# Adaptive-norm product moved from the out-projection into the first stage of a two-block kernel

### What does this kernel compute?

```python
def second_block(x, c, w_ada, b_ada, ...):
    c_act = jax.nn.silu(c)                          # c: (1, 1024)
    ada = c_act @ w_ada[l] + b_ada[l]               # w_ada: 1024 x 3072
    shift, scale, gate = jnp.split(ada, 3, axis=-1)
    h = rms_norm_2(x) * (1.0 + scale) + shift       # x: result of first_block
    ...
    x = x + gate * y

def first_block(x, ...):
    h = rms_norm(x, norm_mix_pre);  proj = h @ w_in          # 20 tiles of 128 columns
    attn = sliding_window_sink_attention(q, k, v, rel_bias, sinks)
    rw = rwkv7_time_mix(...)
    mix = concatenate([attn, rw]) @ w_out                     # the out-projection, 8 tiles
    x = x + rms_norm(mix);  x = x + rms_norm(conv_gated_ffn(rms_norm(x)))
```

### What does the change do?

The silu, the 24 loads, the 24 products and the 24 matmuls move into the first stage. Ring and accumulators lie where projections 10 to 16 are written later. ScalarE issues the first four loads while it prepares `x`, two ahead of the first norm's root, and the other 18 between the write of the bias table and the wait for it. VectorE makes four products ahead of the reciprocal and the other 20 between its evictions of projections 1 to 4. TensorE makes the sums after the first attention scores.

```diff
-        ada_w = at("ada_w", [P, ADA_RING, T], 38)
-        ada_acc = at("ada_acc", [P, 3, T], 46)
+        ada_w = at("ada_w", [P, ADA_RING, T], 32)
+        ada_acc = at("ada_acc", [P, 3, T], 36)
...
             turn(raw_v[:, :], 4)
             scores(0, 0, first=True)
+            pe.wait_ge(S("ada_acc"), ADA_N)
+            for j in range(ADA_N):
+                last = mm(ps[:, 6, j:j + 1], ada_acc[:, j // KT, (j % KT) * P:(j % KT + 1) * P], sm["one"],
+                          start=True, stop=True)
+            last.then_inc(once("ada_mm")[0], 1)
             fill_shift()
...
+                if b == 0:
+                    pe.wait_ge(*once("ada_done"))
                 values(b)
...
             norm_sum(1)
+            norm_sum(2)
             pe.wait_ge(S("gemm_evac"), G_FFN)
-            pe.wait_ge(S("ada_acc"), ADA_N)
-            for j in range(ADA_N):
-                last = mm(ps[:, 0, j:j + 1], ada_acc[:, j // KT, (j % KT) * P:(j % KT + 1) * P], sm["one"],
-                          start=True, stop=True)
-            last.then_inc(once("ada_mm")[0], 1)
-            norm_sum(2)
-            pe.wait_ge(*once("ada_done"))
...
             act.wait_ge(S("par_in"), 16)
+            fn(sm["silu_c"], par("c"), ACT.Silu).then_inc(once("c_silu")[0], 1)
             for k in range(KT):
...
                 fn(sq_a[:, k % 2, :], x_in[:, k, :], ACT.Square).then_inc(S("norm_sq"), 1)
+                if 3 <= k < 3 + ADA_RING:
+                    ada_load(k - 3)
+            for n in range(ADA_RING, ADA_RING + 2):
+                ada_load(n)
             root(0)
             act.wait_ge(*once("bias_cp"))
             act.dma_start(bias_dram, bias_row[0:8, :].unsqueeze(1).to_broadcast([8, P, 384])).then_inc(S("bias_out"), 16)
+            for n in range(ADA_RING + 2, ADA_N):
+                ada_load(n)
             act.wait_ge(S("bias_out"), 16)
             act.dma_start(bias[:, :, :], bass.AP(bias_dram.tensor, 127, [[383, P], [P * 384, 8], [1, 2 * P]]))\
...
-            act.wait_ge(S("cst_in"), 16)
-            fn(sm["silu_c"], par("c"), ACT.Silu).then_inc(once("c_silu")[0], 1)
             def y1_tile(k):
                 g = G_OUT + k
-                for n in range(3 * k + 3 if k else 0, min(3 * k + 6, ADA_N)):
-                    ada_load(n)
...
             vcopy(bias_row[0:8, :], ps[0:8, 6, 0:384]).then_inc(once("bias_cp")[0], 1)
+            dve.wait_ge(*once("c_silu"))
+            for n in range(4):
+                modulation(n)
             dve.wait_ge(S("norm_root"), 1)
             reciprocal(rs0[:, :], rs_of(0)).then_inc(once("rs0_done")[0], 1)
...
+            modulations = {1: range(4, 6), 2: range(6, 12), 3: range(12, 18), 4: range(18, 24)}
             for g in range(5):
                 scaled(g, proj[:, g, :], 6 if g == 2 else 2 * (g % 2))
+                for n in modulations.get(g, ()):
+                    modulation(n)
             scaled(5, raw_v[:, :], 2)
...
             taken(0)
             shift(0)
+            dve.wait_ge(*once("ada_mm"))
+            tt(sm["ada"], ps[:, 6, 0:24], par("b_ada"), ALU.add)
+            ts(sm["ada"][:, 8:16], sm["ada"][:, 8:16], 1.0, None, ALU.add).then_inc(once("ada_done")[0], 1)
             dve.wait_ge(*landed("bias_in"))
             logits(0, 0)
...
-            dve.wait_ge(*once("c_silu"))
             for j in range(4):
-                for n in range(6 * j, 6 * j + 6):
-                    modulation(n)
                 norm_pair(1, j)
...
             norm_pair(2, 3)
-            dve.wait_ge(*once("ada_mm"))
-            tt(sm["ada"], ps[:, 0, 0:24], par("b_ada"), ALU.add)
-            ts(sm["ada"][:, 8:16], sm["ada"][:, 8:16], 1.0, None, ALU.add).then_inc(once("ada_done")[0], 1)
             apply_all(2, 2, nrm_a, lambda k: x1[:, k, :], lambda k: par("g_ffn_pre", k, 1))
```

More of the change, by code:

```diff
@@ L80 @@
 ONCE = {
-    "dve_once": ("neg_row", "bias_cp", "rs0_done", "kinv", "gn_var", "ada_done", "lb_d", "hn_var"),
-    "act_once": ("kn_sqrt", "gn_rstd", "c_silu", "lb_e", "hn_rstd"),
+    "dve_once": ("neg_row", "bias_cp", "rs0_done", "ada_done", "kinv", "gn_var", "lb_d", "hn_var"),
+    "act_once": ("c_silu", "kn_sqrt", "gn_rstd", "lb_e", "hn_rstd"),
     "pe_once": ("bias_mm", "ada_mm"),
```

### Where does the old version spend its time?

The page is one execution under the profiler, slowest core; times in us unless marked ns, Lnnn a source line. Parts: engine busy times, 40 slices in busy tenths (PEclk is TensorE's granted clock), DMA queues, the critical chain, the costliest instruction groups (busy, mean ns, idle before and its releaser), DMA issues.

```text
span 2681.2 us, 45262 instructions
## 1 busy us (share of the span) xinstructions
PE 2522.6 (94%) x18270; PEld 2016.1 (75%) x18270; DVE 1190.4 (44%) x1577; ACT 688.1 (26%) x1035; POOL 872.4 (33%) x498
## 2 busy tenths in 40 slices
PE   8999789988879999999999999999989999989887
PEld 6777589976768888888888888877868777733576
DVE  4477766646473321332133123325450666534252
ACT  3233433331122210220022002212332222255521
POOL 3322000012303344333344333365654455400021
PEclk9999999999869999999999999998989999989798
DMA  4211000005311111111111111142311111220021
GB/s 146 69 32 40 21 3 5 4 18 190 124 71 47 47 47 47 47 54 48 47 47 47 47 53 49 47 141 102 128 61 40 48 48 48 75 79 0 1 89 69
DMA packets 44351, 155.97 MB, mean 58 GB/s; under 512 B 4264, under 2 KB 6568, under 8 KB 43688
## 3 DMA queue, kind: packets, MB, share of 16 engines
q1 hardware_dynamic: 26784, 97.53, 10.7%
q10 hardware_dynamic: 17416, 56.31, 5.9%
HBM read 133.37 MB, written 20.45 MB: 57 GB/s over the span
## 4 chain that ended last, share of the span: by engine, by line
PE 83%; DVE 9%; ACT 4%; issue 2%; DMA 1%; POOL 1%; DVEq 0%; ACTq 0%; POOLq 0%
PE ps L494 51%; PE ps L1021 5%; PE ps L599 5%; PE ps L1044 2%; DVE proj L114 2%; ACT ab L114 2%; PE ps L1121 2%; PE ps L763 1%; PE ps L773 1%; DVE x_lo L114 1%; PE ps L548 1%; PE ps L770 1%; DVE nrm_a L114 1%; DMA ada_w<-wada 1%; PE ps L1141 1%
## 5 line engine op out<-in xcount | busy, mean ns | idle before, releaser
L398 POOL TENSOR_TENSOR w_hi<-w_raw,small 128x1024 fp32r<-128x1024 f32 x178 | 339.6, 1908 | 1502.3 <-PE ps L494 1144.2
L494 PE MATMUL ps<-x_hi,w_hi 128*128 128x512 f32 x1600 | 512.9, 394 | 34.8 <-DVE x_lo L114 16.0
L494 PE MATMUL ps<-x_lo,w_hi 128*128 128x512 f32 x1600 | 508.8, 392 | 0.0
L494 PE MATMUL ps<-x_hi,w_lo 128*128 128x512 f32 x1600 | 508.3, 392 | 0.0
L401 POOL TENSOR_TENSOR w_lo<-w_raw,w_hi 128x1024 fp32r<-128x1024 f32 x178 | 438.5, 2463 | 14.0
L494 PEld LDWEIGHTS ps<-x_hi,w_hi 128*128 128x128 f32 x1600 | 301.4, 189 | 105.6 <-issue 18.7
L494 PEld LDWEIGHTS ps<-x_hi,w_lo 128*128 128x128 f32 x1600 | 303.0, 189 | 63.8
L494 PEld LDWEIGHTS ps<-x_lo,w_hi 128*128 128x128 f32 x1600 | 303.1, 189 | 63.1
L114 DVE SCALAR_TENSOR_TENSOR cv<-ps,cst,cv 128x1023 f32<-128x1023 f32 x64 | 82.1, 1282 | 258.0 <-ACT cv L114 252.7
L494 PE MATMUL ps<-f_hi,w_hi 128*128 128x512 f32 x512 | 170.1, 393 | 3.8 <-POOL w_lo L401 3.8
L494 PE MATMUL ps<-f_hi,w_lo 128*128 128x512 f32 x512 | 168.6, 390 | 0.0
(11 more groups left out here) (289 smaller groups left out, 3818.0 us busy)
## 6 DMA issues: line engine op xcount, KB each, us to landing
w_raw<-wall SPq DMA_DIRECT2D x178, 512.0 KB, 3.4
ada_w<-wada ACTq DMA_DIRECT2D x24, 512.0 KB, 4.7
fill_spill<-stage ACTq DMA_DIRECT2D x24, 256.0 KB, 2.0
x_in<-xT ACTq DMA_DIRECT2D x8, 512.0 KB, 8.6
x<-xT ACTq DMA_DIRECT2D x1, 4096.0 KB, 12.2
x_spill<-x ACTq DMA_DIRECT2D x1, 4096.0 KB, 11.0
x_in<-x_spill ACTq DMA_DIRECT2D x2, 2048.0 KB, 12.7
x_spill<-x ACTq DMA_DIRECT2D x2, 2048.0 KB, 8.2
```

Of the source, the lines that this page charges most:

```text
L398: nc.gpsimd.tensor_tensor(w_hi[:, u, :, :], w_raw[:, u, :, :], sm["one"].unsqueeze(2).to_broadcast([P, KT, P]), ALU.mult).then_inc(S("w_hi ...
L494: last = mm(ps[:, 2 * u + h, :], w[:, u, k, :], x[:, k, h * 512:(h + 1) * 512], start=(k == 0 and w is w_hi and x is hi), stop=(k == KT - ...
```

### How long did it take before?

| | |
|---|---|
| median of 3 runs | 2687.46 us (2681.26 to 2688.48) |
| the profiled execution, its own time | 2682.95 us |
| its span in the trace | 2681.2 us |
| TensorE busy | 2522.6 us (94%) |
| VectorE busy | 1190.4 us (44%) |
| ScalarE busy | 688.1 us (26%) |
| GpSimd busy | 872.4 us (33%) |
| HBM read | 133.37 MB |
| `ada_w` loads | 24 of 512 KB, issued on ScalarE's queue, 4.7 us median to landing |

### What was expected?

The prediction took TensorE to lead the path that sets the end, in the first stage and the out-projection, but for short waits. Gain about 16 us, loss about 21, sum 5 us more: 2692 us, range 2677 to 2706.

### What happened to the run time?

Run time went up by 0.74%.

| | before | after |
|---|---|---|
| median of 6 runs, us | 2684.15 (2681.21 to 2688.48) | 2704.36 (2701.1 to 2708.08) |
| ratio, 95% interval | | 1.0074 (1.0063 to 1.0085) |
| span of the profiled execution, us | 2681.2 | 2702.6 |

The change makes the kernel 0.74% slower, about 20 us; here the kernel before has six runs, three more than in its first table. Where the two traces part can be read from a few marks: the first scan after the attention (`cum` on VectorE) starts at 309.96 before and 346.53 after, 36.6 us late; the first matmul of the FFN starts at 793.53 and 816.70, 23.2 us late; the spans differ by 21.4 us. So the first stage loses about 37 us, the out-projection gives back 13.4, and little happens behind it.

A forecast was written before the change was run, and what follows sets the result against it.

The forecast's parts named there:

- the likeliest case: Whole kernel: 2692 us, 5 us more than before; within 0.3% was given chance 0.45.
- The loss of the first stage: First stage: late loads and products plus the sum's matmuls cost about 21 us.
- lateness of the turn of `v`: First stage: the sixth tile, the next piece and the turn of v follow some 16 us late.
- What the out-projection gives back: Out-projection and the norm's chain behind it: a gain of about 16 us.
- The wait for the eviction of `y1`: Out-projection: TensorE's one wait of 4.1 us, for an eviction that stands behind six ada loads, comes back.
- The norm's tail: After the out-projection's last tile: the norm's chain takes 9.6 us instead of 21.5, 11.9 less.
- Loads late behind the bias table: First stage, ScalarE's queue: loads 6 to 23 stand behind the table's 33 us write, none landing before about 80 us.
- Eighteen products at 1.5 us each, one behind the other: First stage, VectorE: products 6 to 23 take 27 us; projection 3's eviction ends near 91 us, products 12 to 23 near 109.
- The sum at 5.1 us: First stage: the sum's 24 matmuls hold TensorE for three times the 1.69 us of eight such matmuls, 5.1 us.
- a ring that delivers a block only every 2.6 us: First stage: loads share engines with weights, 18 products take 47 us, kernel ends at 2712 us; slower in all 0.40.
- loads that slip past the table: First stage: only the sum's 5.1 us remain against the gain, kernel near 2677 us; no chance of its own given.

### Why was the prediction partly right and partly wrong?

**The outcome and its cause.** The time, 2704.36 us, lies in the range of 2677 to 2706, close to its end; the likeliest case, 2692 us and no change over 0.3%, did not come true: the kernel became 0.74% slower, by some 20 us where 5 had been forecast. The out-projection had 15.6 us to give, which the kernel before without the ada product shows (2670.49 us against 2686.04). In the first stage the product cost some 34 us (2704.36 less 2670.49), since VectorE, which must also release TensorE's next tile, was given the products ahead of its evictions, and the products were late and slow. TensorE then waited 15.1 and 4.3 us and came back at half clock. The loss of the first stage was forecast at 21 us, and by the trace it is 37.9. Of the 16.8 us between them, 7.1 are lateness of the turn of `v`, TensorE's transposes that stand ahead of the first attention scores (23.05 us instead of 16), and 9.7 are the sum and the matmuls around it at the lower clock.

**What the out-projection gives back: 16 us forecast, 15.6 measured.** The sum came out right, in part by luck, for its two terms erred in opposite directions. The wait for the eviction of `y1` was put at 4.1 us; the whole stretch of tiles became 6.1 shorter (93.4 to 87.3), as behind that wait TensorE also ran at a granted clock of 0.60 for 4.3 us (650.7 to 655.0 us, before). The norm's tail was put at 9.6 us and is 13.9 (748.69 to 762.63): the forecast took it as the last square alone, as in the next norm, but the sums of this norm stand behind all the tiles in TensorE's order, so the chain goes from the first sum to the third pair, a square, the last eviction, another square and another pair before the last sum.

**Loads late behind the bias table: right in its effect, wrong in most of its cause.** The forecast was that loads 6 to 23 of the 24 blocks stand behind the slow write in ScalarE's queue and land from about 80 us on; load 6 landed at 81.6. But on SyncE's queue the first such load still took 21.6 us, and the kernel was only some 4 us faster, within the uncertainty. It is the write itself that holds the DMA engines: cut to a sixteenth of its bytes, with the loads left on ScalarE's queue, the loads landed in 4.6 us, the wait of 15.1 us went, and the kernel took 2691.11 us, some 13 less; the kernel before did not change by the same cut. The weight load of 19.4 us on SyncE's queue, in the trace of before, would have shown this.

The Trainium skill says on how many engines the write of 1.5 MB runs ("DMA: Bandwidth & Descriptors", section "Why a DMA increments its semaphore by 16 and not by 1"): on the largest number, up to 16, that divides the slowest dimension of both sides, which is 8 for this table. The measured 44.3% of 16 engines fits 8 of them nearly full. That alone does not make it slow: in the changed kernel all engines together moved up to 426 GB/s around the start of the write (47 to 57 us), and the write alone moved 49; why each of its engines moved so little no run here shows.

**Eighteen products at 1.5 us each, one behind the other: too short; this is the first step that failed.** The forecast ended products 12 to 23 near 109 us; they ended at 115.7. From the first of the eighteen at 81.6 us it took 34.1 us instead of 27: 28.6 in the products, 1.6 each, 2.7 in further waits for loads, and 2.5 in two evictions. So the mean price was only a little low, and the waits between were left out. But the mean hides two prices: 1.28 us for a product alone, and up to 3.24 for one that meets GpSimd's split, so the last six took 11.6 us together, longer than a tile's 10.9. With the short write, loads on time, each group of six again took 11.6 us or more, and TensorE waited 8.8 us for the last eviction. So even with prompt loads the stage has no room for six products ahead of each eviction. The trace of the kernel before would have shown this price too, in VectorE's timeline beside the out-projection:

```profile
658.95 11.59 DVE L114 SCALAR_TENSOR_TENSOR ada_acc<-ada_w,small,ada_acc 128x1024 f32<-128x1024 f32 x6 [0.33 <-DMA ada_w<-wada]
...
680.11 11.59 DVE L114 SCALAR_TENSOR_TENSOR ada_acc<-ada_w,small,ada_acc 128x1024 f32<-128x1024 f32 x6
```

**The sum at 5.1 us: half its price; the second step that failed.** The 24 matmuls took 10.33 us, about the price that they had in the kernel before, where the granted clock was 0.50 as well (739.0 to 749.4 us). The forecast took the full-speed price from a row right behind 67 us of matmuls, where 48 such records of the norm took 5.41 us, and overlooked that its own forecast stall comes first. After the waits the granted clock was 0.50; turn and scores took 2.0 us more as well, and the next piece of the projections 2.5. The stall is not all of it: with the sum moved behind the next piece of the projections, after matmuls at the full clock and with no wait ahead of it, the clock fell from 1.00 to 0.50 while the sum ran, and it took 7.70 us. No run had it at 5.1. In that place the kernel took 2697.61 us, 6.8 less than with the change; the sum was cheaper there, and part of it fell into waits of TensorE for VectorE.

The Trainium skill ("TensorE: Matmul & The Clock Gate", section "What's actually happening") has a gate with two levels, 1.2 and 2.4 GHz, set by how busy TensorE has lately been. The trace agrees: 1.00 in the busy stretch of before, 0.50 behind the waits. The run with the sum behind the next piece adds that the clock also fell where TensorE's busy time has no gap.

**The rivals.** A clear loss was forecast for a ring that delivers a block only every 2.6 us (2712 us), a figure that no row had shown; the loss came, but with about 1.75 us a block, from waits for loads, slow products and a low clock. The other way, loads that slip past the table (2677 us), did not come even with the short write: 2691.11 us.

**What stays open.** The 34 us of the first stage divide into some 13 for the table's write, measured by a run of its own, and some 21 that stay without it (2691.11 against 2670.49 us). The trace of the run with the short write adds these up: the turn of `v` starts 9.6 us late, turn and scores take 1.7 more, the sum 7.6, and the next piece 8.3 instead of 5.7, 21.5 in all. The place of the sum, worth some 7 us on top of the change, is a part of this. That the 9.6 us are the products' own time ahead of the evictions is read from the traces: no run put the evictions ahead of the products, and the low clock was not run apart. Short write and later sum were not run together.

### What carries over to other kernels?

Work that moves into a stage where TensorE sets the pace has to fit every queue and every in-order engine there, not their mean load: here VectorE was busy for about a tenth of each tile's time, yet six products ahead of an eviction took longer than a tile. Before loads are put beside a slow transfer, look at how long any load beside it takes to land, on whichever queue. And price matmuls behind a forecast stall at the low clock, and a run of one-column matmuls at what a trace shows for as many of them.

### What did the runs show of the hardware that was not expected?

- A write of 1.5 MB from 8 partitions takes 33 us at about 49 GB/s, and 512 KB loads on either hardware queue need 14 to 33 us to land meanwhile, against 3.5 to 5.3 without it.
- A VectorE product with two SBUF inputs and GpSimd's split slow each other: 1.28 to 3.25 us for the product, 1.89 to 2.80 and 2.39 to 3.26 us for the two halves of the split.
- The granted clock fell from 1.00 to 0.50 during 24 one-column matmuls (48 records, 7.70 us) that followed full-speed matmuls without a gap.
